# Summing the experts' output rows with TensorE diagonals instead of VectorE multiply-adds

## The chip, the cores and the metric

The kernel runs on one core of a Trainium2 chip. The metric is the device time of one execution in microseconds (us), lower is better. The kernel before takes 11505.73 us, the median of three runs (11464.73, 11505.73 and 11508.0). The profile and the trace come from one more execution, taken by the hardware profiler.

Engines are named as the profile names them: PE is TensorE's matmul, PEld its weight load, DVE is VectorE, ACT is ScalarE, POOL is GpSimd, SP is SyncE. A name such as SPq is that engine's instruction queue.

## The reference, cut to what matters

The model has two layers and 640 tokens of width 1024. Most of a layer (projections, four token mixers, a merge) isn't touched by the change. The last part of each layer, a product-key expert retrieval, is:

```python
def block(xb):                     # xb: tokens x 1024, after modulation
    qh = (xb @ wq).reshape(t, 8, 2, 128)
    s = einsum('thpd,hpnd->thpn', qh, keys)            # 8 heads x 2 x 128 scores
    sv, si = top_k(s, 16)
    cand = sv[:, :, 0, :, None] + sv[:, :, 1, None, :] # 16 x 16 sums for each head
    best, pos = top_k(cand, 16)
    e = the expert numbers of the 16 best, from si at pos
    g = softmax(best)
    act = gelu(einsum('thkd,td->thk', u_tab[e], xb))   # 128 dot products a token
    return einsum('thk,thkd->td', g * act, v_tab[e])   # 128 weighted rows a token
x = layer_norm(alpha * x + gate * y)
```

Each token picks 8 heads x 16 = 128 experts. For each it reads one row of 1024 floats of `u_tab` (dot product with the token) and one of `v_tab` (added to the output with a weight).

## The kernel before, in words

The 640 tokens are five tiles of 128. For each layer a stage for the first tile, a hardware loop over three more, and a stage for the last run `expert_stage` (lines 566 to 684), so there are ten of these stages in the program. All engines meet in a barrier between stages.

Inside a stage one token sits in each of the 128 partitions, and 256 gathers follow each other: 128 of `u_tab` rows (the **U half**), then 128 of `v_tab` rows (the **V half**). A gather is an indirect DMA that POOL issues (line 605); it brings 128 rows of 4 KB, 512 KB, into one of 16 slots of the tile `row`. POOL issues the gather for a slot when the row that was 16 earlier has been used (`s_used`). At the end of a stage, once the next tile's expert numbers are known (`route.s.idx`), POOL also issues the first 16 U gathers of the next tile, so each stage begins with 16 U rows there.

- U half: for each of 128 rows VectorE runs one multiply-and-sum of row and `h` (line 654), which gives one column of `hid`.
- Between the halves: GELU on `hid` (VectorE with one Tanh on ACT), times `g`, gives `wt`, 128 weights a token (lines 658 to 664).
- V half: for each of 128 rows VectorE multiplies the row by its weight and adds it to one of two sums (lines 672 and 675, with two sums in turn).
- End: the two sums are added (line 681), multiplied by `gate`, added to the scaled `x`, normalized (lines 552 to 560) and stored by SP.

While it does this, the stage also **routes the next tile** (class `Route`), except in a layer's last tile, which has none to route. PE computes its scores at the start of the stage, ACT copies them out of PSUM, and VectorE does the top-16 searches and the rest in 33 portions, written as a generator: 16 portions on key scores, one that forms the candidates, 8 searches of candidates, and 8 for the softmax's start, the expert numbers and the weights `g`. The order on VectorE is written out by hand: a portion is run ahead of each row n with n % 6 == 2 from row 20 on. That puts 18 portions in the U half and 15 in the V half.

SP loads at the start of a stage the expert numbers, then seven tiles for `s_in` (`x`, `shift`, `scale`, `gate`, `gamma`, `beta`, `g`), then the five of the route. VectorE's first instruction (line 641) waits for all seven.

PE does nothing in the experts but the route's 16 transposes and 16 products at the start of a stage.

Of the kernel before, what the change touches and what calls it, by code (L numbers as in the profile page):

```python
# [11 lines left out]
ALU = mybir.AluOpType  # L12
# [389 lines left out]
class Route:  # L402
# [37 lines left out]
    def tensor(self, pe):  # L440
        s = self.s
        pe.wait_ge(s.load, 16 * self.LOADS)
        for b in range(self.HP):
            t = pe.transpose(self.pt[:, b // 4, (b % 4) * P:(b % 4 + 1) * P], self.q[:, b, :], self.ident[:])  # L444
            if b % 4 == 3:
                t.then_inc(s.t, 1)
        for b in range(self.HP):
            if b % 4 == 0:
                pe.wait_ge(s.q, b // 4 + 1)
            mm = pe.matmul(self.ps[:, b // 4, (b % 4) * P:(b % 4 + 1) * P], self.qT[:, b, :], self.keys[:, b, :],  # L450
                           start=True, stop=True)
            if b % 4 == 3:
                mm.then_inc(s.mm, 1)

    def read_scores(self, act):
        s = self.s
        for b in range(4):
            act.wait_ge(s.t, b + 1)
            act.copy(self.qT[:, 4 * b:4 * b + 4, :].rearrange("p a b -> p (a b)"), self.pt[:, b, :]).then_inc(s.q, 1)
        for b in range(4):  # L460
            act.wait_ge(s.mm, b + 1)
            act.copy(self.sc[:, 4 * b:4 * b + 4, :].rearrange("p a b -> p (a b)"), self.ps[:, b, :]).then_inc(s.sc, 1)

    def exponentials(self, act):
        s = self.s
# [97 lines left out]
SLOTS = 16  # L563


def expert_stage(nc, e, l, i, row, s_rows, first, last):


# [3 lines left out]
    turn = l * TILES + i  # L572
    with Stage(nc, "expert") as st:
        x, h = st.sb("x", [P, D]), st.sb("h", [P, D])
        junk, sums = st.sb("junk", [P, 2, D]), st.sb("sums", [P, 2, D])
# [4 lines left out]
        s_idx, s_in, s_used, s_dve, s_cub, s_tanh, s_var, s_std, s_x, s_out = (  # L580
            st.sem(n) for n in ("idx", "in", "used", "dve", "cub", "tanh", "var", "std", "x", "out"))
        route = Route(st, e, l, i + 1) if route_next else None
        with nc.Block() as block:
            @block.sync
            def _(sp):
                sp.dma_start(idx[:], rows(e.EIDX, i * P)).then_inc(s_idx, 16)
                ld = Loads(sp, s_in)
                ld(x[:], rows(e.X, i * P))
                for buf, part in ((shift, 3), (scale, 4), (gate, 5)):
                    ld(buf[:], e.MOD[i, part * D:(part + 1) * D].partition_broadcast(P))  # L590
                ld(gamma[:], e.ln2_g[l].partition_broadcast(P))
                ld(beta[:], e.ln2_b[l].partition_broadcast(P))
                ld(g[:], rows(e.G, i * P))
                if route_next:
                    route.load(sp)
                    route.store(sp)
                sp.wait_ge(s_x, 1)
                sp.dma_start(rows(e.X, i * P), sums[:, 0, :]).then_inc(s_out, 16)
                sp.wait_ge(s_out, 16)

            @block.gpsimd
            def _(pool):
# [7 lines left out]
                pool.wait_ge(s_idx, 16)  # L610
                for n in range(0 if first else SLOTS, 2 * PICKS):
                    if n >= SLOTS:
                        pool.wait_ge(s_used, n - SLOTS + 1)
                    gather(n, idx)
                if route_next:
                    pool.wait_ge(route.s.idx, 1)
                    for n in range(SLOTS):
                        pool.wait_ge(s_used, 2 * PICKS - SLOTS + n + 1)
                        gather(n, route.idx)

            if route_next:
                @block.tensor
                def _(pe):
                    route.tensor(pe)

            @block.scalar
            def _(act):
                if route_next:
                    route.read_scores(act)
                act.wait_ge(s_cub, 1)  # L630
                act.activation(th[:], cub[:], ACT.Tanh, scale=0.7978845608028654).then_inc(s_tanh, 1)
                if route_next:
                    route.exponentials(act)
                act.wait_ge(s_var, 1)
                act.activation(mv[:, 3:4], mv[:, 2:3], ACT.Sqrt).then_inc(s_std, 1)

            @block.vector
            def _(dve):
                step = Chain(dve, s_dve)
                dve.wait_ge(s_in, 16 * 7)  # L640
# [3 lines left out]
                def arrived(n):  # L644
                    dve.wait_ge(s_rows[n % SLOTS], turn * (16 * per_tile) + 16 * (n // SLOTS + 1))
# [15 lines left out]
                step(dve.tensor_tensor(wt[:], hid[:], g[:], ALU.mult))  # L661
                dve.wait_ge(s_tanh, 1)
                step(dve.tensor_scalar(th[:], th[:], 0.5, 0.5, ALU.mult, ALU.add))
                step(dve.tensor_tensor(wt[:], wt[:], th[:], ALU.mult))
                for n in range(PICKS, 2 * PICKS):
                    if n % 6 == 2:
                        next(portions, None)
                    arrived(n)
                    k = n - PICKS
                    acc = sums[:, n % 2, :]  # L670
                    if k < 2:
                        ins = dve.tensor_scalar(acc, row[:, n % SLOTS, :], wt[:, k:k + 1], None, ALU.mult)
                    else:
                        dve.wait_ge(s_used, n - 1)  # L674
# [3 lines left out]
                assert next(portions, None) is None  # L678
                dve.wait_ge(s_used, 2 * PICKS)
                acc = sums[:, 0, :]  # L680
                step(dve.tensor_tensor(acc, acc, sums[:, 1, :], ALU.add))
                step(dve.tensor_tensor(acc, acc, gate[:], ALU.mult))
                step(dve.scalar_tensor_tensor(out=acc, in0=x[:], scalar=ALPHA, in1=acc, op0=ALU.mult, op1=ALU.add))  # L683
                norm_steps(dve, step, s_var, s_std, acc, stats, mv, gamma, beta).then_inc(s_x, 1)


def merge_stage(nc, e, l):
# [1677 lines left out]
```

## Time and profile before

| | us |
|---|---|
| median of three runs | 11505.73 |
| span of the profiled execution | 11569.3 |
| PE busy in the span | 4979.2 |
| DVE busy in the span | 6635.5 |
| POOL busy in the span | 4844.4 |
| ACT busy in the span | 1285.8 |

The profiled execution shows its span alone; its own device time isn't listed beside the runs. Its span lies 63.6 us above their median. Busy time is an average over stages of different kinds: the experts take two stretches of it, one for each layer, from 3740 to 5790 us and from 9498 to 11553 us.

### The profile page before, as it was taken

To read this page: it belongs to the slowest core of one execution; us is meant where nothing else is said; L and a number is where in the kernel's file an instruction comes from. 1 tells how busy PE (TensorE), PEld (TensorE's weight loads), DVE (VectorE), ACT (ScalarE), POOL (GpSimd) and SP (SyncE) were. 2 spreads that over 40 slices of the span, in tenths; PEclk is the share of its full clock that TensorE was granted. 3 is DMA by queue.
4 is the path that set the end of the run, shared out by engine and by line. 5 is a ranking of instruction groups with operands and counts; after the bars stand their busy time and mean duration, and the time that the engine had idled before them with its cause. 6 is when DMAs were issued, how large, how long until landed. Compare 5 with 4: busy or idle time off the path is not lost. (4 is left out here: it accounts for less than half of the span.)

```text
span 11569.3 us, 78677 instructions
## 1 busy us (share of the span) xinstructions
PE 4979.2 (43%) x26538; PEld 4019.4 (35%) x26538; DVE 6635.5 (57%) x8797; ACT 1285.8 (11%) x1948; POOL 4844.4 (42%) x3168
## 2 busy tenths in 40 slices
PE   6998354358684000000069983553586740000000
PEld 3886354348633000000038763443586330000000
DVE  3332534542235988988933325345422459889888
ACT  0002222221110000000000022222221100000000
POOL 1320424422102776776713204244231027767766
PEclk8995677667787555555589956776687875555555
DMA  4320211220132999998943302102202239999989
GB/s 156 126 104 27 86 53 33 82 85 27 66 126 93 341 328 331 338 325 329 374 154 120 106 31 80 58 29 86 81 27 100 93 130 323 330 332 342 329 325 359
DMA packets 627902, 1985.29 MB, mean 172 GB/s; under 512 B 73397, under 2 KB 97845, under 8 KB 620729
## 3 DMA queue, kind: packets, MB, share of 16 engines
q0 software_dynamic: 368640, 1342.34, 31.6%
q1 hardware_dynamic: 258922, 638.85, 15.3%
q8 instruction: 160, 2.62, 0.1%
q14 instruction: 180, 1.47, 0.0%
HBM read 1835.90 MB, written 151.36 MB: 172 GB/s over the span
## 5 line engine op out<-in xcount | busy, mean ns | idle before, releaser
L605 POOL DMA_INDIRECT experts_row<-in_peer_u,expert_idx x1152 | 1502.8, 1305 | 863.3 <-issue 346.7
L654 DVE CUSTOM_DVE_ANT_0 expert_junk<-experts_row,expert_h 128x1024 f32<-128x1024 f32 x1280 | 1519.1, 1224 | 127.8 <-DMA experts_row<-in_peer_u,expert_idx 85.5
L675 DVE SCALAR_TENSOR_TENSOR expert_sums<-experts_row,expert_wt,expert_sums 128x1024 f32<-128x1024 f32 x1260 | 1565.1, 1305 | 29.8 <-remote 10.8
L605 POOL DMA_INDIRECT experts_row<-in_peer_v,expert_idx x1280 | 1359.8, 1062 | 485.2 <-issue 372.3
L334 POOL TENSOR_TENSOR proj_wl<-proj_w,proj_wh 128x4096 fp32r<-128x4096 f32 (+1 forms) x56 | 499.6, 8921 | 2227.1 <-DVE proj_wh L382 2227.1
L444 PE MATMUL expert_pt<-expert_ident,expert_q 128*128 128x128 f32 x128 | 29.2, 422 | 2680.6 <-DMA expert_iota<-in_iota 2680.6
L444 PEld LDWEIGHTS expert_pt<-expert_ident,expert_q 128*128 128x128 f32 x128 | 26.1, 226 | 2682.2 <-DMA expert_iota<-in_iota 2682.2
L311 PE MATMUL proj_ps<-proj_wl,proj_hT 128*128 128x512 f32 (+1 forms) x2240 | 882.6, 394 | 97.3 <-POOL proj_wl L334 97.3
L311 PE MATMUL proj_ps<-proj_wh,proj_hT 128*128 128x512 f32 (+1 forms) x2240 | 881.7, 394 | 0.0
L311 PE MATMUL proj_ps<-proj_wh,proj_hTl 128*128 128x512 f32 (+1 forms) x2240 | 881.1, 393 | 0.0
L187 PE MATMUL mod_ps<-mod_w,mod_c_in 128*2 128x512 f32 x384 | 173.9, 611 | 834.1 <-DMA mod_w<-in_w_mod 834.1
L324 DVE COPY proj_o<-proj_ps 128x512 f32<-128x512 f32 (+1 forms) x112 | 76.8, 686 | 750.7 <-PE proj_ps L311 750.7
L311 PEld LDWEIGHTS proj_ps<-proj_wl,proj_hT 128*128 128x128 f32 x2240 | 422.9, 189 | 197.4 <-issue 98.8
L311 PEld LDWEIGHTS proj_ps<-proj_wh,proj_hT 128*128 128x128 f32 x2240 | 422.9, 189 | 98.7
L311 PEld LDWEIGHTS proj_ps<-proj_wh,proj_hTl 128*128 128x128 f32 x2240 | 422.8, 189 | 98.8
L2122 POOL TENSOR_TENSOR rw_lev<-rw_nm,rres_levels 128x1024 f32<-128x1024 f32 x140 | 357.0, 2566 | 198.2 <-PE rw_ps L2036 178.4
L378 DVE SCALAR_TENSOR_TENSOR proj_dist<-proj_w 128x2048 f32<-128x2048 f32 (+1 forms) x112 | 288.3, 2574 | 241.3 <-PE proj_ps L311 238.9
L1444 POOL TENSOR_TENSOR gdn_lev<-gdn_a,gres_levels 128x512 f32<-128x512 f32 x140 | 214.9, 1549 | 495.2 <-DVE gdn_a L1477 432.7
L1626 POOL TENSOR_TENSOR hg_kl<-hg_kT,hg_ex 128x1024 f32<-128x1024 f32 x70 | 194.4, 2782 | 516.9 <-ACT hg_ex L1664 516.5
L187 PEld LDWEIGHTS mod_ps<-mod_w,mod_c_in 128*2 128x2 f32 x384 | 31.8, 86 | 974.4 <-issue 946.0
L2156 DVE TENSOR_TENSOR rw_invT<-rw_invT,rw_ps 128x512 f32<-128x512 f32 x120 | 82.6, 688 | 492.7 <-PE rw_ps L2045 492.7
L2112 POOL TENSOR_TENSOR rw_kd<-rw_x,rw_dec 128x1024 f32<-128x1024 f32 x10 | 23.6, 2364 | 776.0 <-ACT rw_emid L2085 776.0
(486 smaller groups left out, 11775.5 us busy)
## 6 DMA issues: line engine op xcount, KB each, us to landing
proj_w<-in_w_in SPq DMA_DIRECT2D x46, 2048.0 KB, 9.8
mod_w<-in_w_mod SPq DMA_DIRECT2D x24, 2048.0 KB, 7.8
scratch_PR<-proj_o SPq DMA_DIRECT2D x46, 1024.0 KB, 5.3
rprep_xs<-scratch_PR SPq DMA_DIRECT2D x30, 928.0 KB, 13.7
gprep_xs<-scratch_PR SPq DMA_DIRECT2D x30, 768.0 KB, 7.8
scratch_RQ<-rprep_res SPq DMA_DIRECT2D x10, 2304.0 KB, 7.2
merge_gates<-scratch_PR SPq DMA_DIRECT2D x10, 2048.0 KB, 7.3
experts_row<-in_peer_v,expert_idx POOLq DMA_INDIRECT x1280
```

What stands on the lines that cost most here:

```text
L187: mm = pe.matmul(ps[0:2, j % 2, :], c_in[:, k, :], w[:, j % 2, k, :], start=(k == 0), stop=(k == KD - 1))
L311: mm = pe.matmul(ps[:, m, 0:width], ours[:, k, m * P:(m + 1) * P], theirs[:, b, k, 0:width], start=(k == 0 and n_product == 0), stop=(k == ...
L324: copy(o[:, b, m, 0:width], ps[:, m, 0:width]).then_inc(s, 1)
L334: pool.tensor_tensor(w_low[:, b, :, cols], w[:, b, :, cols], w_high[:, b, :, cols], ALU.subtract).then_inc(s_low, 1)
L378: dve.scalar_tensor_tensor(out=dist[:, :, cols], in0=w[:, b, blocks, cols], scalar=4097.0, in1=w[:, b, blocks, cols], op0=ALU.mult, op1=AL ...
L605: pool.indirect_dma_start(out=row[:, n % SLOTS, :], out_offset=None, in_=e.peer_u if n < PICKS else e.peer_v, in_offset=bass.IndirectOffse ...
L654: dve.tensor_tensor_reduce(junk[:, n % 2], row[:, n % SLOTS, :], h[:], 1.0, 0.0, ALU.mult, ALU.add, hid[:, n:n + 1]).then_inc(s_used, 1)
L675: ins = dve.scalar_tensor_tensor(out=acc, in0=row[:, n % SLOTS, :], scalar=wt[:, k:k + 1], in1=acc, op0=ALU.mult, op1=ALU.add)
L1444: pool.tensor_tensor(of_dir(lev[:, v % 2], d), of_dir(a, d), over4(r.levels[:, v, d, :]), ALU.mult).then_inc(sd[d].lev, 1)
L1626: pool.tensor_tensor(kl[:, v % 2], kT[:], ex[:, v % 2], ALU.mult).then_inc(s.kl, 1)
L2122: pool.tensor_tensor(of_dir(lev[:, v % 2], d), of_dir(nm, d), over8(r.levels[:, v, d, :]), ALU.mult).then_inc(sd[d].lev, 1)
L2156: dve.tensor_tensor(part, part, change, ALU.add).then_inc(sd[d].xt, 1)
```

## The change

In the V half the weighted sum moves to TensorE. For each k of 128, ACT multiplies an identity matrix by the column `wt[:, k]`, one weight for each partition, which gives a diagonal 128x128 matrix (four buffers, `diag`). PE multiplies this diagonal by the gathered row tile, in two halves of 512 columns, and accumulates all 128 in two banks of PSUM (`acc`). POOL's wait for a free slot of a V row is on PE's count (`s_mmused`). VectorE runs the rest of the routing in one go after `wt` is written, then waits for PE's last product and reads `acc` times `gate` from PSUM. In the U half a portion is run ahead of rows 22, 34, 46 and so on, which is 9 portions; 24 are left for the V half. The addition of two sums (line 681) is gone. SP loads an eighth tile (`eye`, 64 KB) that VectorE's first instruction also waits for. The route's exponential on ACT stands between the diagonals for k = 63 and k = 64. The route's PSUM tiles shrink from four banks each to two, used in turn. The stage has three more semaphores.

```diff
-        self.pt, self.ps = st.ps("pt", [P, 4, CHUNK]), st.ps("ps", [P, 4, CHUNK])
+        self.pt, self.ps = st.ps("pt", [P, 2, CHUNK]), st.ps("ps", [P, 2, CHUNK])
...
+DIAGS = 4
...
+        eye, diag = st.sb("eye", [P, P]), st.sb("diag", [P, DIAGS, P])
+        acc = st.ps("acc", [P, 2, CHUNK])
...
+        def row_free(eng, n):
+            if n >= PICKS:
+                eng.wait_ge(s_mmused, n - PICKS + 1)
+            else:
+                eng.wait_ge(s_used, n + 1)
...
+                ld(eye[:], e.ident)
...
-                        pool.wait_ge(s_used, n - SLOTS + 1)
+                        row_free(pool, n - SLOTS)
...
-            if route_next:
-                @block.tensor
-                def _(pe):
+            @block.tensor
+            def _(pe):
+                if route_next:
                     route.tensor(pe)
+                for k in range(PICKS):
+                    pe.wait_ge(s_diag, k + 1)
+                    arrived(pe, PICKS + k)
+                    for half in range(2):
+                        mm = pe.matmul(acc[:, half, :], diag[:, k % DIAGS, :],
+                                       row[:, (PICKS + k) % SLOTS, half * CHUNK:(half + 1) * CHUNK],
+                                       start=(k == 0), stop=(k == PICKS - 1))
+                    mm.then_inc(s_mmused, 1)
...
-                if route_next:
-                    route.exponentials(act)
+                act.wait_ge(s_wt, 1)
+                for k in range(PICKS):
+                    if route_next and k == PICKS // 2:
+                        route.exponentials(act)
+                    if k >= DIAGS:
+                        act.wait_ge(s_mmused, k + 1 - DIAGS)
+                    act.activation(diag[:, k % DIAGS, :], eye[:], ACT.Copy, scale=wt[:, k:k + 1])                       .then_inc(s_diag, 1)
...
-                    if n >= SLOTS and n % 6 == 2:
+                    if n >= SLOTS and (n - SLOTS) % 12 == 6:
                         next(portions, None)
...
-                step(dve.tensor_tensor(wt[:], wt[:], th[:], ALU.mult))
-                for n in range(PICKS, 2 * PICKS):
-                    if n % 6 == 2:
-                        next(portions, None)
-                    arrived(n)
-                    k = n - PICKS
-                    acc = sums[:, n % 2, :]
...
-                        ins = dve.scalar_tensor_tensor(out=acc, in0=row[:, n % SLOTS, :], scalar=wt[:, k:k + 1],
-                                                       in1=acc, op0=ALU.mult, op1=ALU.add)
-                    ins.then_inc(s_used, 1)
...
-                step(dve.tensor_tensor(acc, acc, sums[:, 1, :], ALU.add))
...
+                dve.tensor_tensor(wt[:], wt[:], th[:], ALU.mult).then_inc(s_wt, 1)
+                dve.wait_ge(s_wt, 1)
+                for _ in portions:
+                    pass
+                out = sums[:]
+                dve.wait_ge(s_mmused, PICKS)
+                step(dve.tensor_tensor(out, acc[:].rearrange("p a b -> p (a b)"), gate[:], ALU.mult))
```

## Rows read from the trace of the kernel before

**Rows 1.** The head of the page.

```profile
span 11569.3 us, 78677 instructions
```

**Rows 2.** The page's costliest groups: busy us, mean ns; idle before, releaser.

```profile
L605 POOL DMA_INDIRECT experts_row<-in_peer_u,expert_idx x1152 | 1502.8, 1305 | 863.3 <-issue 346.7
...
L675 DVE SCALAR_TENSOR_TENSOR expert_sums<-experts_row,expert_wt,expert_sums 128x1024 f32<-128x1024 f32 x1260 | 1565.1, 1305 | 29.8 <-remote 10.8
```

**Rows 3.** U halves of eight routing tiles: length, PE, PEld, DVE, ACT, POOL, PEclk, DMA, GB/s.

```profile
3739.90:3932.00 192.10, 7.56 (x48) 7.37 (x48) 180.92 (x393) 4.69 (x8) 155.31 (x118) 0.52 0.94 346
...
10772.50:10964.10 191.60, 8.15 (x48) 7.96 (x48) 181.42 (x393) 5.97 (x9) 154.47 (x116) 0.52 0.90 312
sum 1552.00, PE 61.66 PEld 59.95 DVE 1451.84 ACT 45.03 POOL 1248.38; mean PE 7.71 PEld 7.49 DVE 181.48 ACT 5.63 POOL 156.05
```

**Rows 4.** V halves of the same tiles, last U operation to last V operation.

```profile
3932.00:4132.20 200.20, 0.00 (x0) 0.00 (x0) 190.36 (x207) 1.90 (x3) 145.81 (x140) 0.50 0.96 359
...
10964.10:11163.70 199.60, 0.00 (x0) 0.00 (x0) 190.41 (x207) 1.90 (x3) 145.45 (x140) 0.50 0.96 361
sum 1593.40, PE 0.00 PEld 0.00 DVE 1523.37 ACT 15.21 POOL 1161.83; mean PE 0.00 PEld 0.00 DVE 190.42 ACT 1.90 POOL 145.23
```

**Rows 5.** The two tiles without routing, one a layer: U half, V half, twice.

```profile
5430.80:5608.80 178.00, 0.00 (x0) 0.00 (x0) 155.66 (x256) 0.00 (x0) 140.65 (x117) 0.50 0.93 336
5608.80:5781.00 172.20, 0.00 (x0) 0.00 (x0) 163.47 (x134) 1.59 (x2) 127.93 (x124) 0.50 0.99 384
11192.90:11381.80 188.90, 0.00 (x0) 0.00 (x0) 154.82 (x256) 0.00 (x0) 148.48 (x121) 0.50 0.91 330
11381.80:11543.60 161.80, 0.00 (x0) 0.00 (x0) 160.28 (x134) 1.59 (x2) 114.69 (x120) 0.50 0.99 393
```

**Rows 6.** TensorE's float32 products in the merge: minimum, median and maximum ns.

```profile
L779 PEld LDWEIGHTS merge_ps<-merge_wb,merge_yT x640: 186/190/338, 3177.0 to 9154.4; 128*128 128x128 f32 x160
L779 PE MATMUL merge_ps<-merge_wb,merge_yT x640: 592/592/1221, 3177.0 to 9154.8; 128*128 128x512 f32 x160
L832 DVE TENSOR_TENSOR merge_t<-merge_ps,merge_gate x20: 691/692/693, 3248.1 to 9191.9; 128x512 f32<-128x512 f32 x20
```

**Rows 7.** The same products in order of time: start us, us.

```profile
3189.57 18.19 PE L779 MATMUL merge_ps<-merge_wb,merge_yT 128*128 128x512 f32 x42
```

**Rows 8.** PE there by stretch: length, PE busy, PEclk, DMA, GB/s; then a projection's.

```profile
3177.00:3183.10 6.10, 6.09 (x7) 0.50 1.02 409
3183.10:3258.20 75.10, 70.36 (x186) 1.00 0.54 211
...
200.00:880.00 680.00, 664.89 (x2885) 538.31 (x2885) 239.33 (x141) 41.86 (x72) 205.07 (x23) 0.99 0.33 116
```

**Rows 9.** POOL and DVE in order of time in a U half, around one portion.

```profile
4701.03 1.99 POOL L605 DMA_INDIRECT experts_row<-in_peer_u,expert_idx  x1 [0.30 <-issue]
...
4703.27 0.29 DVE L476 MAX8 expert_sv<-expert_sc 128x8 f32<-128x128 f32 x1
4703.31 0.94 POOL L605 DMA_INDIRECT experts_row<-in_peer_u,expert_idx  x1 [0.30 <-issue]
...
4705.30 1.23 DVE L654 CUSTOM_DVE_ANT_0 expert_junk<-experts_row,expert_h 128x1024 f32<-128x1024 f32 x1 [0.23 <-DVE expert_si L480]
```

**Rows 10.** The same view, between the halves of a tile (its last U operation ends 4780.7).

```profile
4781.62 0.31 ACT L631 ACTIVATE expert_th<-expert_cub 128x128 f32<-128x128 f32 x1 [183.53 <-DVE expert_cub L660]
...
4782.29 0.29 DVE L664 TENSOR_TENSOR expert_wt<-expert_wt,expert_th 128x128 f32<-128x128 f32 x1
```

**Rows 11.** The same view, the end of that tile and the next one's loads.

```profile
4977.60 1.23 DVE L681 TENSOR_TENSOR expert_sums<-expert_sums 128x1024 f32<-128x1024 f32 x1
...
4996.70 0.60 SPq L103 DMA_DIRECT2D expert_g<-scratch_G  x1
4997.35 0.54 SPq L103 DMA_DIRECT2D expert_ident<-in_ident  x1
...
5005.20 1.23 DVE L641 TENSOR_TENSOR expert_h<-expert_x,expert_scale 128x1024 f32<-128x1024 f32 x1 [18.17 <-DMA expert_g<-scratch_G]
```

More of the change, by code:

```diff
@@ L442, in tensor @@
         pe.wait_ge(s.load, 16 * self.LOADS)
[L443 to L453, printed above, removed]
+        for g in range(4):
+            if g >= 2:
+                pe.wait_ge(s.q, g - 1)
+            for c in range(4):
+                t = pe.transpose(self.pt[:, g % 2, c * P:(c + 1) * P], self.q[:, 4 * g + c, :], self.ident[:])
+            t.then_inc(s.t, 1)
+        for g in range(4):
+            pe.wait_ge(s.q, g + 1)
+            if g >= 2:
+                pe.wait_ge(s.sc, g - 1)
+            for c in range(4):
+                b = 4 * g + c
+                mm = pe.matmul(self.ps[:, g % 2, c * P:(c + 1) * P], self.qT[:, b, :], self.keys[:, b, :],
+                               start=True, stop=True)
+            mm.then_inc(s.mm, 1)
     def read_scores(self, act):
         s = self.s
[L457 to L462, printed above, removed]
+        flat = lambda ap: ap.rearrange("p a b -> p (a b)")
+        for g in range(4):
+            act.wait_ge(s.t, g + 1)
+            act.copy(flat(self.qT[:, 4 * g:4 * g + 4, :]), self.pt[:, g % 2, :]).then_inc(s.q, 1)
+        for g in range(4):
+            act.wait_ge(s.mm, g + 1)
+            act.copy(flat(self.sc[:, 4 * g:4 * g + 4, :]), self.ps[:, g % 2, :]).then_inc(s.sc, 1)
     def exponentials(self, act):
@@ L574, in expert_stage @@
         x, h = st.sb("x", [P, D]), st.sb("h", [P, D])
-        junk, sums = st.sb("junk", [P, 2, D]), st.sb("sums", [P, 2, D])
+        junk, sums = st.sb("junk", [P, 2, D]), st.sb("sums", [P, D])
         shift, scale, gate, gamma, beta = (st.sb(n, [P, D]) for n in ("shift", "scale", "gate", "gamma", "beta"))
@@ L579, in expert_stage, with arrived @@
         stats, mv = st.sb("stats", [P, 2, 6]), st.sb("mv", [P, 5])
+        eye, diag = st.sb("eye", [P, P]), st.sb("diag", [P, DIAGS, P])
+        acc = st.ps("acc", [P, 2, CHUNK])
         s_idx, s_in, s_used, s_dve, s_cub, s_tanh, s_var, s_std, s_x, s_out = (
             st.sem(n) for n in ("idx", "in", "used", "dve", "cub", "tanh", "var", "std", "x", "out"))
+        s_wt, s_diag, s_mmused = st.sem("wt"), st.sem("diag"), st.sem("mmused")
         route = Route(st, e, l, i + 1) if route_next else None
+        def row_free(eng, n):
[3 more added lines that the diff above has]
+                eng.wait_ge(s_used, n + 1)
+        def arrived(eng, n):
+            eng.wait_ge(s_rows[n % SLOTS], turn * (16 * per_tile) + 16 * (n // SLOTS + 1))
         with nc.Block() as block:
@@ L597, in _ @@
                 sp.wait_ge(s_x, 1)
-                sp.dma_start(rows(e.X, i * P), sums[:, 0, :]).then_inc(s_out, 16)
+                sp.dma_start(rows(e.X, i * P), sums[:]).then_inc(s_out, 16)
                 sp.wait_ge(s_out, 16)
@@ L639, in _ @@
                 step = Chain(dve, s_dve)
-                dve.wait_ge(s_in, 16 * 7)
+                dve.wait_ge(s_in, 16 * 8)
                 step(dve.tensor_tensor(h[:], x[:], scale[:], ALU.mult))
                 step(dve.tensor_tensor(h[:], h[:], shift[:], ALU.add))
-                def arrived(n):
-                    dve.wait_ge(s_rows[n % SLOTS], turn * (16 * per_tile) + 16 * (n // SLOTS + 1))
                 portions = route.vector(dve) if route_next else iter(())
                 for n in range(PICKS):
-                    if n >= SLOTS and n % 6 == 2:
+                    if n >= SLOTS and (n - SLOTS) % 12 == 6:
                         next(portions, None)
-                    arrived(n)
+                    arrived(dve, n)
                     if n >= 2:
@@ L663, in _ @@
                 step(dve.tensor_scalar(th[:], th[:], 0.5, 0.5, ALU.mult, ALU.add))
-                step(dve.tensor_tensor(wt[:], wt[:], th[:], ALU.mult))
-                for n in range(PICKS, 2 * PICKS):
-                    if n % 6 == 2:
-                        next(portions, None)
-                    arrived(n)
-                    k = n - PICKS
-                    acc = sums[:, n % 2, :]
[L671 to L674, printed above, removed]
-                        ins = dve.scalar_tensor_tensor(out=acc, in0=row[:, n % SLOTS, :], scalar=wt[:, k:k + 1],
-                                                       in1=acc, op0=ALU.mult, op1=ALU.add)
-                    ins.then_inc(s_used, 1)
-                assert next(portions, None) is None
-                dve.wait_ge(s_used, 2 * PICKS)
-                acc = sums[:, 0, :]
-                step(dve.tensor_tensor(acc, acc, sums[:, 1, :], ALU.add))
-                step(dve.tensor_tensor(acc, acc, gate[:], ALU.mult))
-                step(dve.scalar_tensor_tensor(out=acc, in0=x[:], scalar=ALPHA, in1=acc, op0=ALU.mult, op1=ALU.add))
-                norm_steps(dve, step, s_var, s_std, acc, stats, mv, gamma, beta).then_inc(s_x, 1)
+                dve.tensor_tensor(wt[:], wt[:], th[:], ALU.mult).then_inc(s_wt, 1)
[5 more added lines that the diff above has]
+                step(dve.tensor_tensor(out, acc[:].rearrange("p a b -> p (a b)"), gate[:], ALU.mult))
+                step(dve.scalar_tensor_tensor(out=out, in0=x[:], scalar=ALPHA, in1=out, op0=ALU.mult, op1=ALU.add))
+                norm_steps(dve, step, s_var, s_std, out, stats, mv, gamma, beta).then_inc(s_x, 1)
 def merge_stage(nc, e, l):
```

3 lines of the change are left out of this document (2 added, 1 removed).

## The prediction

> **What bounds the kernel now.** I read the page first, then the windows of the ten expert stages half by half, then single instructions in order of time. The experts are two stretches of about 2055 us, some 4,110 of the span of 11569.3 us [rows 1]; nothing else is touched. POOL's gathers and VectorE's 1,260 multiply-adds of 1305 ns stand at the top of the groups [rows 2], so the question is which of them each half waits for.
>
> The U half of a routing tile takes 1552.0 / 8 = 194.0 us, with VectorE busy 181.5 and POOL 156.1 [rows 3]. POOL needs 0.30 us more between two gathers [rows 2, 9], some 35 us for the 117 gathers, so POOL too is occupied for about 191 of the 194 us: both engines are near full. The two tiles without routing tell them apart: 18 portions fewer for VectorE, and the half still takes 178.0 and 188.9 us, with VectorE idle for 22 and 34 us of it [rows 5]. So gathers set the pace as soon as VectorE has less to do.
>
> The V half of a routing tile takes 1593.4 / 8 = 199.2 us, with VectorE busy for 190.4 [rows 4]. Here VectorE sets the end. Without routing the half takes 172.2 and 161.8 us [rows 5], and the DMA engines show a share of 0.99 at 384 and 393 GB/s: there VectorE and the DMA are about level. Per row the V half costs 199.2 / 128 = 1.56 us with routing and 1.26 to 1.35 without. The change replaces VectorE's part of that by TensorE's, so TensorE's price for a row decides.
>
> **The V half after.** A row is two products of 128x128 by 128x512 in float32. The merge has the same shape. Its line makes 16 blocks x 2 halves x 10 tiles = 320 products, and the trace holds 640 MATMULs [rows 6]: two for each product, so a row is four. At the full level of the clock (granted 1.00, 2.4 GHz) 42 of them in unbroken succession took 18.19 us, 0.433 us each, weight loads of 0.190 us hidden [rows 6, 7]. The 592 ns of a single MATMUL includes its latency and isn't the pace. A row then costs 4 x 0.433 = 1.73 us, and 128 rows 221.7 us. This is already more than the 199.2 us of the whole half today.
>
> PE is idle in the U half but for the route, so it begins at the low level. In the merge it began at a granted 0.50 (1.2 GHz), and the first 7 MATMULs took 6.10 us before 1.00 was granted [rows 8], 0.871 us each; against 7 x 0.433 = 3.03 us that loses 3.1 us a tile. Between 0 and twice that are the bounds. I take 3.1, since the work is the same and as dense. Once at 1.00 it stayed there while PE was kept busy, 0.99 over 680 us of a projection [rows 8].
>
> Around it: from the last U operation to `wt` 1.9 us [rows 10], unchanged; the first diagonal 0.31 us on ACT (the Tanh of the same 128x128 shape [rows 10]) and about 0.6 for three handovers, an estimate of about the size of the idle 0.23 us behind a dependent step [rows 9]. The half becomes 1.9 + 0.9 + 221.7 + 3.1 = **227.6 us**. Against the windows: eight tiles 8 x 227.6 - 1593.4 = +227.4 us, and the two without routing 2 x 227.6 - 334.0 = +121.2. Together **+349**.
>
> What I cost at nothing in this half, and what hides it: VectorE's 24 portions (15 of them cost 190.4 - 161.9 = 28.5 us of busy time today [rows 4, 5], so 24 need about 46 of 228 us); ACT's other 127 diagonals, 0.31 us each against 1.73 a row, four ahead of PE (6.9 us), so the exponential between diagonals 63 and 64 doesn't reach PE either; VectorE's last portion waits for that exponential, until about 64 x 1.73 + 6 = 117 us, which leaves 110. POOL waits on PE's count for each slot, with the next tile's 16 U gathers queued behind; it needs 0.94 + 0.30 = 1.24 us a gather beside other work [rows 9], under 1.73, and 16 slots are 28 us ahead. If TensorE were faster, gathers would be late next. SP's stores of the route wait for VectorE as before; the store of `x` queued behind them is later than both.
>
> **The U half after.** Nine portions leave it. One takes 4705.30 - 4703.27 = 2.0 us [rows 9], so VectorE alone would give back 18 us. But gathers set the pace then. Bounds: nothing, and 194.0 - 178.0 = 16.0 us, the shorter half without any portion [rows 3, 5]; a loss is excluded, since both halves without portions are shorter. All 18 portions are worth 10.6 us on the mean of the two, nine of them half of that if it is even, more if they fit in VectorE's idle 22 to 34 us. I take 7 us, 8 x 7 = **-56**.
>
> A gather that is issued beside U operations took 1.99 us, one beside a top-16 search 0.94 [rows 9]. The Trainium skill (SBUF — State Buffer, "Who interferes with whom") has a rule for that: a VectorE instruction with two SBUF inputs contends with a GpSimd instruction that reads SBUF, and the one that comes second is blocked. By that rule portions are POOL's free moments, taking them out gives the half nothing, and the sum would be 56 us higher. The trace agrees for the single gather, but the two tiles without portions were faster, not equal, so I keep 7.
>
> **The ends.** The addition of two sums goes, 1.25 us with its step (1.23 us busy [rows 11]); the `gate` product now reads PSUM, at most two reads of 0.692 us for 512 columns [rows 6] against 1.23, +0.15: -1.1 x 10 = **-11**. The eighth load stands behind `g` on SP's queue, and VectorE's first instruction ended its wait on the last of the seven, 8.5 us after SP issued it [rows 11]. The next issue comes 0.65 us later [rows 11], so I take +0.65 x 10 = **+6.5**, between 0 (64 KB beside 3.2 MB) and twice that. The route's five loads move back by the same and are first needed 20 rows later. PSUM tiles used in turn delay the scores by a few copies, before row 22 needs them. Three more semaphores to clear are under 0.5 us a stage, an estimate from the 5 us in which a stage ends.
>
> **Sum.** +349 - 11 + 6.5 - 56 = +289 us on the profiled execution, 11569.3 to 11858. That span lies 63.6 us above the median of the runs, so I put the difference on the median: 11505.7 + 289 = **11795 us**, 2.5% slower.
>
> **Rivals.**
> - *Weight loads exposed.* Each row begins behind two waits (diagonal, gather), where the merge in its run of 42 met one every 8 MATMULs. If the first load of a row can't be taken ahead of the products before it, a row costs 0.190 us more: 24.3 x 10 = +243, 12038 us. It decides where a wait is met late. Against it: the waits are met four diagonals and 16 rows ahead, and in the projection, which waits every 24 MATMULs, PE was busy for 664.9 of 680 us [rows 8]. Chance 0.10.
> - *The clock stays low.* 512 MATMULs at 0.871 us are 446 us, +224 on each half: 14040 us. Against it: the merge's rise after 6.1 us [rows 8]. A row at 1.73 us is slower than a gather, so PE shouldn't run dry and fall back. Chance 0.03.
> - *The other side: two MATMULs for a row, not four.* A row at 0.87 us would put the V half on the gathers: 140 of 0.524 MB at 393 GB/s [rows 4, 5] are 187 us, -12 x 8 = -98, nothing on the two tiles without routing, and with the other terms -98 - 11 + 6.5 - 56 = -158: 11347 us. It decides below about 1.46 us a row. Against it stands the count of 640 for 320 products. Chance 0.05.
> - *The V half keeps its length*, because something in it that isn't seen pays TensorE's 28 us back, or the sum isn't done as the diff says: 11506 us, chance 0.03. I find no row for it; the U half alone would have to shrink by 44 us, and with no portions at all it shrank by 16 at most.
>
> **Numbers.** The forecast itself has 0.79. Its bounds: low, the U half at 178.0 (-72), no time at the low level (-31) and the load free (-6.5), 11685; high, no gain in the U half (+56), twice the load's price and the semaphores (+11), and the 63.6 us of the profiled execution in proportion in the experts, shorter halves to start from (+23), 11885. I put the range at 11680 to 11960, which reaches half of the way from there to 12038, since the first rival's loads may be exposed on some rows alone. Outside lie the other rivals and the full first one. A measurement of this kernel can tell about 0.5%, 57 us, from no change. Faster: 0.05 (two MATMULs). Same: 0.03. Slower: 0.92.
>
> **What would show it.** In the profile after: 5,120 MATMULs in the experts' sum, 0.43 us apart, PEclk at 1.00 in V halves but for their first 6 us, DMA share down to about 0.8, VectorE waiting for PE at the end of each V half for some 110 us, V halves of 228 us in all ten tiles alike, U halves near 187. A U half under 175, a V half under 210, or PE with gaps at each row makes the prediction wrong at that step.

## The result, and the profile after

The change makes the kernel slower: 11894.94 us, the median of four runs (11886.21 to 11902.05), against 11498.85 us for four runs before (11464.73 to 11508.0). The ratio is 1.0351, 95% interval 1.0333 to 1.0369. The forecast was 11795 us, range 11680 to 11960.

The page of the kernel after has TensorE's new products at the top (columns as in [rows 2]).

```profile
span 11891.4 us, 88983 instructions
...
L651 PE MATMUL expert_acc<-experts_row,expert_diag 128*128 128x512 f32 x5120 | 2222.3, 597 | 1892.9 <-ACT expert_diag L669 1892.9
...
L627 POOL DMA_INDIRECT experts_row<-in_peer_u,expert_idx x1152 | 1507.6, 1309 | 860.6 <-issue 347.8
L687 DVE CUSTOM_DVE_ANT_0 expert_junk<-experts_row,expert_h 128x1024 f32<-128x1024 f32 x1280 | 1530.7, 1225 | 241.3 <-DMA experts_row<-in_peer_u,expert_idx 223.4
...
L703 DVE TENSOR_TENSOR expert_sums<-expert_acc,expert_gate 128x1024 f32<-128x1024 f32 x10 | 12.2, 1225 | 1368.3 <-PE expert_acc L651 1368.3
```

The 1,260 multiply-adds of [rows 2] are gone. In their place stand 5,120 MATMULs, and VectorE waits 1368 us for TensorE at the ten ends (L703). The gathers of U rows take 1309 ns each, 1305 before: nothing there got faster.

The windows of the kernel after show the halves: U halves of the eight routing tiles, then their V halves (up to VectorE's first read of the sum), then both halves of the two tiles without routing. Columns are as in [rows 3].

```profile
3745.50:3938.00 192.50, 7.62 (x48) 7.03 (x48) 167.63 (x328) 4.69 (x8) 155.91 (x121) 0.52 0.95 346
...
11013.20:11204.70 191.50, 8.65 (x48) 8.07 (x48) 166.94 (x328) 4.69 (x8) 154.39 (x116) 0.52 0.90 313
sum 1549.70, PE 64.36 PEld 59.70 DVE 1338.93 ACT 37.49 POOL 1252.63; mean PE 8.04 PEld 7.46 DVE 167.37 ACT 4.69 POOL 156.58
...
3938.00:4163.40 225.40, 222.82 (x512) 98.48 (x512) 50.78 (x144) 52.83 (x131) 135.06 (x139) 0.98 0.90 325
...
11204.70:11430.90 226.20, 222.26 (x512) 98.26 (x512) 50.81 (x146) 54.11 (x132) 136.29 (x140) 0.98 0.90 325
sum 1806.30, PE 1777.38 PEld 785.81 DVE 406.64 ACT 430.39 POOL 1085.83; mean PE 222.17 PEld 98.23 DVE 50.83 ACT 53.80 POOL 135.73
...
5541.40:5708.90 167.50, 0.00 (x0) 0.00 (x0) 155.80 (x256) 0.00 (x0) 129.81 (x118) 0.50 0.95 358
5708.90:5935.30 226.40, 222.48 (x512) 98.32 (x512) 1.54 (x7) 53.91 (x131) 115.07 (x123) 0.98 0.80 292
11459.30:11641.30 182.00, 0.00 (x0) 0.00 (x0) 155.60 (x256) 0.00 (x0) 144.62 (x117) 0.50 0.92 329
11641.30:11867.70 226.40, 222.45 (x512) 98.31 (x512) 1.57 (x8) 53.92 (x131) 116.03 (x124) 0.98 0.81 292
```

Where the time came from, profile against profile (11891.4 - 11569.3 = +322 us): V halves of routing tiles 1806.3 - 1593.4 = +213 [rows 4], V halves of the other two 452.8 - 334.0 = +119 [rows 5]. The U halves of routing tiles, 1549.7 against 1552.0 [rows 3], gave nothing back, though VectorE's busy time in them fell from 181.5 to 167.4 us each. All V halves are alike now, 225 to 227 us with PE busy for 222 of them: one engine sets them.

### The profile page after: what moved, and what is told of

Same layout as the page of the kernel before. It is cut to its first block and busy times, and to the rows that moved or that the text cites. A ratio compares the mean times of both kernels' runs of the same rounds, so it can differ in the third digit from the quotient of the medians.

```text
span 11891.4 us, 88983 instructions
## 1 busy us (share of the span) xinstructions
PE 7222.5 (61%) x31658; PEld 5028.7 (42%) x31658; DVE 5067.7 (43%) x7507; ACT 1795.4 (15%) x3228; POOL 4740.8 (40%) x3168
## 3 DMA queue, kind: packets, MB, share of 16 engines
q0 software_dynamic: 368640, 1342.34, 31.4%
## 5 line engine op out<-in xcount | busy, mean ns | idle before, releaser
L651 PE MATMUL expert_acc<-experts_row,expert_diag 128*128 128x512 f32 x5120 | 2222.3, 597 | 1892.9 <-ACT expert_diag L669 1892.9
L651 PEld LDWEIGHTS expert_acc<-experts_row,expert_diag 128*128 128x128 f32 x5120 | 982.5, 192 | 3127.6 <-issue 3127.6
L627 POOL DMA_INDIRECT experts_row<-in_peer_u,expert_idx x1152 | 1507.6, 1309 | 860.6 <-issue 347.8
L687 DVE CUSTOM_DVE_ANT_0 expert_junk<-experts_row,expert_h 128x1024 f32<-128x1024 f32 x1280 | 1530.7, 1225 | 241.3 <-DMA experts_row<-in_peer_u,expert_idx 223.4
L627 POOL DMA_INDIRECT experts_row<-in_peer_v,expert_idx x1280 | 1251.9, 978 | 806.2 <-PE expert_acc L651 672.0
L669 ACT ACTIVATE expert_diag<-expert_eye,expert_wt 128x128 f32<-128x128 f32 x1280 | 510.4, 401 | 1658.8 <-PE expert_acc L651 1651.8
L703 DVE TENSOR_TENSOR expert_sums<-expert_acc,expert_gate 128x1024 f32<-128x1024 f32 x10 | 12.2, 1225 | 1368.3 <-PE expert_acc L651 1368.3
L324 ACT COPY proj_o<-proj_ps 128x512 f32<-128x512 f32 (+1 forms) x168 | 97.8, 582 | 1955.7 <-PE proj_ps L311 1955.7
L1145 POOL TENSOR_TENSOR gprep_xs<-gprep_xs,gprep_cw 128x1536 f32<-128x1536 f32 x10 | 36.9, 3689 | 688.1 <-DMA gprep_rope<-in_rope 683.1
```

The costliest lines, as they stand in the source:

```text
L324: copy(o[:, b, m, 0:width], ps[:, m, 0:width]).then_inc(s, 1)
L627: pool.indirect_dma_start(out=row[:, n % SLOTS, :], out_offset=None, in_=e.peer_u if n < PICKS else e.peer_v, in_offset=bass.IndirectOffse ...
L651: mm = pe.matmul(acc[:, half, :], diag[:, k % DIAGS, :], row[:, (PICKS + k) % SLOTS, half * CHUNK:(half + 1) * CHUNK], start=(k == 0), sto ...
L669: act.activation(diag[:, k % DIAGS, :], eye[:], ACT.Copy, scale=wt[:, k:k + 1]) .then_inc(s_diag, 1)
L1145: step(pool.tensor_tensor(xs[:, 1, :], xs[:, 1, :], cw[:, 1, :], ALU.mult))
```

## The experiments

After is 11894.9 us throughout. Ratios are against the kernel before, run on the same chip beside them (11498.75 us for the first four kernels, 11509.16 us for the others). Windows are always the U halves or V halves of the eight routing tiles, of which the sum line is shown. V halves here run from the last U operation to VectorE's product with `gate`, so they hold the addition of two sums where a kernel has one; by this measure those of [rows 4] are 1.25 us longer, 200.4 us.

**The kernel before, once more.** No edit.

> The kernel before, unchanged, for a second profile. Theory A (the profiled execution of before, span 11569.3 us, was a slow one by chance or by its chip): this span lies near the median of the runs, 11500 us, and the halves of its routing tiles are shorter than 194.0 and 199.2 us by 3 to 4 us each. Theory B (a profile costs before some 60 us that it doesn't cost after): the span is again near 11570 us while the time of the same execution is near 11500 us.

Its time was 11545.89 us with a span of 11544.1. So a profiled execution's span and time agree within 2 us, and theory B is out. Theory A is half right: this time, too, lies above the median of the runs, by 47 us, and the U halves are only 1 us shorter (193.0 us), but the V halves are shorter by more than expected. The sum line of its V halves:

```profile
sum 1552.80, PE 0.00 PEld 0.00 DVE 1533.57 ACT 15.21 POOL 1163.47; mean PE 0.00 PEld 0.00 DVE 191.70 ACT 1.90 POOL 145.43
```

They are 1552.8 / 8 = 194.1 us each, where the first profile had 200.4 us [rows 4]. VectorE is busy for 191.7 of them. So the V halves of the first profile are 6.3 us longer than those of a second execution of the same kernel, and a measure of the change from them is too small by about that. What lengthened them there isn't settled.

**No portion in the U half.** All 33 portions run in the V half.

```diff
-                    if n >= SLOTS and (n - SLOTS) % 12 == 6:
-                        next(portions, None)
```

> After, with all 33 portions of the routing in the V half and none in the U half (nothing else changed). Theory A (VectorE's portions cost the U half time, half by half): the U halves of the eight routing tiles fall from 193.8 us toward those of the two tiles without routing, 167.5 and 182.0 us, so by 10 to 20 us each, 80 to 160 us in all. Theory B (the U half is set by POOL's gathers, which are held up by U operations whether portions stand between them or not): the U halves stay within 3 us of 193.8 us and the time within 0.3% of after. V halves stay at 225 to 227 us under both, since VectorE needs about 65 of these for 33 portions.

Measured: 11725.34 us, ratio 1.0195 (1.0173 to 1.0218), 170 us below after. Sum lines of its U halves and V halves, and its group of U gathers:

```profile
sum 1385.70, PE 62.02 PEld 57.35 DVE 1246.82 ACT 37.27 POOL 1084.38; mean PE 7.75 PEld 7.17 DVE 155.85 ACT 4.66 POOL 135.55
...
sum 1804.10, PE 1775.26 PEld 783.76 DVE 526.76 ACT 430.32 POOL 1075.69; mean PE 221.91 PEld 97.97 DVE 65.84 ACT 53.79 POOL 134.46
...
L627 POOL DMA_INDIRECT experts_row<-in_peer_u,expert_idx x1152 | 1336.2, 1160 | 858.9 <-issue 347.7 <-DMA expert_idx<-scratch_EIDX 267.0 <-DVE expert_hid L685 244.1
```

U halves fall from 193.7 to 173.2 us. That is theory A's size. V halves don't move, though VectorE does 15 us more in them: the routing is fully covered there. But the gather itself got shorter, 1309 to 1160 ns, which theory A has no place for.

**Eighteen portions in the U half**, as before the change.

```diff
-                    if n >= SLOTS and (n - SLOTS) % 12 == 6:
+                    if n >= SLOTS and n % 6 == 2:
```

> After, with 18 portions of the routing in the U half, ahead of every sixth row as in the kernel before, and 15 in the V half. With 9 the U halves took 193.8 us, with none 173.1. Theory A (U halves are set by gathers held up behind U operations that run back to back, and one portion in twelve rows is enough to put VectorE behind): a further nine portions cost little, U halves at 192 to 200 us, the time within 0.5% of after. Theory B (each portion adds its 2 us to the half): U halves at 210 us or more, the time 130 us or more above after.

Measured: 11880.3 us, ratio 1.0315 (1.0293 to 1.0337), 15 us below after, which isn't clear of the runs' spread. The sum line of its U halves:

```profile
sum 1550.20, PE 64.59 PEld 59.91 DVE 1452.11 ACT 37.53 POOL 1253.52; mean PE 8.07 PEld 7.49 DVE 181.51 ACT 4.69 POOL 156.69
```

193.8 us with 18 portions, 193.7 with 9, 173.2 with none. VectorE's work differs by 14 us between the first two and the half doesn't. POOL's time is the same in both, 156.7 and 156.6 us. So the half follows the gathers, and portions act on it only through them.

**The token tile in PSUM.** The second operand of each U operation is taken out of SBUF.

```diff
-        x, h = st.sb("x", [P, D]), st.sb("h", [P, D])
+        x, h = st.sb("x", [P, D]), st.ps("h", [P, D])
```

> After, with the modulated token tile h in PSUM instead of SBUF, so that each U operation reads one operand from SBUF and one from PSUM. Theory A (a U operation with two SBUF operands holds up POOL's gather): gathers beside U operations fall from up to 1.99 us to 0.94 us, U halves fall to what VectorE or the DMA engines allow, 165 to 175 us, and the time falls by 150 to 300 us below after. Theory B (gathers are slow in the U half for another reason, the DMA engines or their rings): the gathers' times and the U halves stay within 3 us, the time within 0.3% of after.

Measured: 11603.1 us, ratio 1.0093 (1.0071 to 1.0115), 292 us below after. First instructions in order of time from a U half of after, then from this kernel, its sum line of U halves, and its group of U gathers:

```profile
5199.34 1.22 DVE L687 CUSTOM_DVE_ANT_0 expert_junk<-experts_row,expert_h 128x1024 f32<-128x1024 f32 x1
...
5200.49 1.22 DVE L687 CUSTOM_DVE_ANT_0 expert_junk<-experts_row,expert_h 128x1024 f32<-128x1024 f32 x1
5200.53 1.98 POOL L627 DMA_INDIRECT experts_row<-in_peer_u,expert_idx  x1 [0.31 <-issue]
...
5202.82 1.31 POOL L627 DMA_INDIRECT experts_row<-in_peer_u,expert_idx  x1 [0.30 <-issue]
```

```profile
5030.74 1.21 DVE L687 CUSTOM_DVE_ANT_0 expert_junk<-experts_row,expert_h 128x1024 f32<-128x1024 f32 x1
5031.51 0.93 POOL L627 DMA_INDIRECT experts_row<-in_peer_u,expert_idx  x1 [0.30 <-issue]
...
5031.88 1.22 DVE L687 CUSTOM_DVE_ANT_0 expert_junk<-experts_row,expert_h 128x1024 f32<-128x1024 f32 x1
5032.75 0.94 POOL L627 DMA_INDIRECT experts_row<-in_peer_u,expert_idx  x1 [0.31 <-issue]
...
sum 1304.30, PE 62.85 PEld 58.16 DVE 1290.86 ACT 37.38 POOL 947.12; mean PE 7.86 PEld 7.27 DVE 161.36 ACT 4.67 POOL 118.39
...
L627 POOL DMA_INDIRECT experts_row<-in_peer_u,expert_idx x1152 | 1080.7, 938 | 887.3 <-DVE expert_hid L687 383.8 <-DMA expert_idx<-scratch_EIDX 266.7 <-issue 236.8
```

The same gathers beside the same operations take 938 ns instead of 1309, and the U half is 163.0 us with VectorE busy for 161.4: VectorE's own time, with nothing else on the path. POOL now waits for VectorE (383.8 us), and VectorE no longer for rows. This settles the U half: a U operation with both operands in SBUF holds up the gather that is issued beside it. The Trainium skill (SBUF — State Buffer, "Who interferes with whom") states this of VectorE instructions with two SBUF inputs and GpSimd instructions that read SBUF; the runs agree for this operation, 1309 against 938 ns.

**The kernel before with the token tile in PSUM.** The same line, with the route's PSUM tiles cut to two banks as in the change; the sum stays on VectorE.

```diff
-        x, h = st.sb("x", [P, D]), st.sb("h", [P, D])
+        x, h = st.sb("x", [P, D]), st.ps("h", [P, D])
...
-        self.pt, self.ps = st.ps("pt", [P, 4, CHUNK]), st.ps("ps", [P, 4, CHUNK])
+        self.pt, self.ps = st.ps("pt", [P, 2, CHUNK]), st.ps("ps", [P, 2, CHUNK])
```

> The kernel before with h in PSUM, and the route's PSUM tiles of two banks as after has them, to make room; the sum stays on VectorE. If a U operation's second SBUF operand is what holds the gathers, U halves of routing tiles fall from 193 us to what VectorE needs with 18 portions, 147 + 18 x 2.0 = 183 us at most and 180 at least, those of the two other tiles to 154 us; V halves stay at 194 to 199 us; the time falls by 90 to 170 us below before. If not, the time stays within 0.3% of before.

Measured: 11351.91 us, ratio 0.9858 (0.984 to 0.9876), 157 us below before. Sum lines of U halves and V halves:

```profile
sum 1453.20, PE 62.26 PEld 57.61 DVE 1422.90 ACT 45.17 POOL 964.90; mean PE 7.78 PEld 7.20 DVE 177.86 ACT 5.65 POOL 120.61
...
sum 1547.00, PE 0.00 PEld 0.00 DVE 1527.71 ACT 15.21 POOL 1101.44; mean PE 0.00 PEld 0.00 DVE 190.96 ACT 1.90 POOL 137.68
```

U halves are 181.7 us, V halves 193.4, VectorE busy for 178 and 191 of them. Both halves now follow VectorE. With the gathers free on both sides the change costs 11603.1 - 11351.9 = 251 us, though its U halves hold nine portions fewer.

**Half the sum.** One product of 512 columns a row instead of two; the other 512 columns of the output are left out but for the first row.

```diff
-                    for half in range(2):
+                    for half in range(1 if k else 2):
...
-                                       start=(k == 0), stop=(k == PICKS - 1))
+                                       start=(k == 0), stop=(k == PICKS - 1 or half == 1))
```

> After, with the second half of the 512-column products left out but for the first row, so two MATMULs a row in place of four (the second 512 columns of the experts' output are left out of the sum). Theory A (four MATMULs of 0.43 us a row set the V half): with 0.87 us a row, TensorE is no longer its bound and the gathers are; V halves of the eight routing tiles fall from 225.8 us to 170 to 190 us, those of the two others to 160 to 175 us, and the time falls by 400 to 550 us to below before. Theory B (waits or handovers of the row, the diagonal or the slots set the pace): V halves fall by less than half of TensorE's 111 us saved and stay above 205 us.

Measured: 11426.46 us, ratio 0.9936 (0.9915 to 0.9957), 468 us below after. The sum line of its V halves with one window of them, the waits in that window (us in total, times, longest), and the DMA issues at the end of a stage, first of this kernel and then of after:

```profile
4749.50:4918.90 169.40, 141.27 (x258) 41.17 (x258) 50.81 (x146) 54.14 (x132) 129.43 (x132) 0.97 1.01 396
...
sum 1365.60, PE 1132.07 PEld 324.57 DVE 406.35 ACT 430.57 POOL 1042.33; mean PE 141.51 PEld 40.57 DVE 50.79 ACT 53.82 POOL 130.29
...
POOL experts_row L627 <- issue: 31.4, 103, 0.3
...
PE expert_acc L651 <- DMA experts_row<-in_peer_v,expert_idx: 23.5, 102, 1.4
POOL experts_row L627 <- PE expert_acc L651: 8.8, 29, 0.3
...
4927.25 0.33 SPq L620 DMA_DIRECT2D scratch_X<-expert_sums  x1
...
4929.46 0.94 POOL L627 DMA_INDIRECT experts_row<-in_peer_u,expert_ridx  x1 [0.30 <-issue]
...
4944.59 0.35 SPq L607 DMA_DIRECT2D expert_idx<-scratch_EIDX  x1
```

```profile
5070.82 0.33 SPq L620 DMA_DIRECT2D scratch_X<-expert_sums  x1
5076.39 0.35 SPq L607 DMA_DIRECT2D expert_idx<-scratch_EIDX  x1
```

V halves fall from 225.8 to 170.7 us: the count of MATMULs had set them. What sets them now is the arrival of rows, for which PE waits 102 times in this half. Two things are level behind that, and no run separates them: the DMA engines, at a share of 1.01 and 396 GB/s, and POOL, which issues a gather as soon as the one before is done (busy for 129.4 us, idle for 31.4 + 8.8 us and never longer than 0.3 us, together the whole half). Part of the gain is lost again at the end of a stage. POOL is still issuing the next tile's first gathers when SP stores `x`, and from that store to the next stage's first load 17.3 us pass instead of 5.6.

**Rows shared out.** Of each four V rows TensorE takes three and VectorE the fourth, which it adds up in SBUF; one portion runs ahead of each of VectorE's rows; a last addition joins the sums.

```diff
+SHARE, EARLY = 4, 0
+def on_dve(k):
+    return k % SHARE == SHARE - 1
...
-                for k in range(PICKS):
-                    pe.wait_ge(s_diag, k + 1)
+                for j, k in enumerate(ours):
+                    pe.wait_ge(s_diag, j + 1)
...
-                for _ in portions:
-                    pass
+                for c, k in enumerate(k for k in range(PICKS) if on_dve(k)):
+                    next(portions, None)
...
+                        ins = dve.scalar_tensor_tensor(out=out, in0=row[:, n % SLOTS, :], scalar=wt[:, k:k + 1],
+                                                       in1=out, op0=ALU.mult, op1=ALU.add)
...
+                step(dve.tensor_tensor(out, acc[:].rearrange("p a b -> p (a b)"), out, ALU.add))
```

> After, with the V rows shared out: of each four, three to TensorE's diagonals and the fourth to VectorE's multiply-add in SBUF, with one portion of the routing ahead of each of these; one addition more at the end. Theory A (TensorE's 1.72 us a row is the V half's only bound): 96 rows take 165 us, the V halves fall from 225.8 to 170 to 180 us, the stage's end grows by up to 13 us as with half the sum, since gathers then are late; the time falls to 11420 to 11520 us, about level with before. Theory B (moving rows between engines costs more in handovers): V halves above 190 us, the time above 11600 us.

Measured: 11488.85 us, ratio 0.9986 (0.9974 to 0.9998), level with before. Sum lines of U halves and V halves:

```profile
sum 1562.40, PE 65.92 PEld 61.26 DVE 1338.02 ACT 37.53 POOL 1266.51; mean PE 8.24 PEld 7.66 DVE 167.25 ACT 4.69 POOL 158.31
...
sum 1417.70, PE 1353.28 PEld 582.17 DVE 724.14 ACT 327.72 POOL 1099.60; mean PE 169.16 PEld 72.77 DVE 90.52 ACT 40.97 POOL 137.45
```

V halves are 177.2 us with the whole sum computed, 16.9 us under the 194.1 of the second profile of before. U halves are unchanged at 195.3, and VectorE waits 274.4 us for the loads at its ten starts against 192.2 in after, so the stages' ends grow again, by 10 us at each of the eight that follow a routing tile. That and V halves 6 us longer than half the sum's leave it level with before.

**Both.** Rows shared out, `h` in PSUM, no portion in the U half (two ahead of each of VectorE's first twelve V rows), the route's exponential ahead of the 57th diagonal instead of the 65th, and ACT's wait for the identity behind the Tanh. The lines on `SHARE` are against the run before, the others against after.

```diff
-        x, h = st.sb("x", [P, D]), st.sb("h", [P, D])
+        x, h = st.sb("x", [P, D]), st.ps("h", [P, D])
...
-SHARE, EARLY = 4, 0
+SHARE, EARLY = 4, 12
...
-                act.wait_ge(s_in, 16 * 8)
                 act.wait_ge(s_cub, 1)
                 act.activation(th[:], cub[:], ACT.Tanh, scale=0.7978845608028654).then_inc(s_tanh, 1)
+                act.wait_ge(s_in, 16 * 8)
...
-                    if n >= SLOTS and (n - SLOTS) % 12 == 6:
-                        next(portions, None)
```

> After, with h in PSUM, the V rows shared out three to one between TensorE and VectorE, all 33 portions in the V half, and ACT's wait for the identity moved behind the Tanh so that its table is loaded early. If U halves are free of the held gathers and V halves free of TensorE's bound: U halves at 150 to 158 us, V halves at 168 to 180 us, the stage's end up to 13 us longer, and a time of 11000 to 11150 us, 3 to 4.3% under before. If the gathers' own pace takes the gain back (POOL's 1.24 us each, or the DMA engines at 390 GB/s, which is 1.34 us each), 256 gathers take 318 to 344 us of a stage that leaves them some 335, and the time stays above 11200 us.

Measured: 11045.27 us, ratio 0.9597 (0.9583 to 0.9611): faster than both kernels, by 464 us than before and 850 us than after. Sum lines of U halves and V halves, with one window of the latter, and instructions in order of time between two halves:

```profile
sum 1250.40, PE 62.98 PEld 58.33 DVE 1213.55 ACT 45.23 POOL 927.59; mean PE 7.87 PEld 7.29 DVE 151.69 ACT 5.65 POOL 115.95
...
4607.10:4778.70 171.60, 167.45 (x384) 73.82 (x384) 105.96 (x251) 39.99 (x99) 132.50 (x128) 0.98 1.02 403
sum 1372.00, PE 1339.33 PEld 590.50 DVE 846.69 ACT 319.95 POOL 1045.12; mean PE 167.42 PEld 73.81 DVE 105.84 ACT 39.99 POOL 130.64
...
4605.90 1.22 DVE L695 CUSTOM_DVE_ANT_0 expert_junk<-experts_row,expert_h 128x1024 f32<-128x1024 f32 x1
...
4608.94 0.29 DVE L705 TENSOR_TENSOR expert_wt<-expert_wt,expert_th 128x128 f32<-128x128 f32 x1
```

U halves 156.3 us, V halves 171.5. In the V half PE is busy for 167 us and the DMA engines show a share of 1.02 at 403 GB/s, and POOL, with 0.30 us ahead of each of its 128 gathers, is occupied for 132.5 + 38.4 = 171 us: the three are level now. Several edits were made at once here; what each of them gave wasn't measured.

## Why the prediction was right, and where it was off

**The V half, right.** Forecast 227.6 us, measured 225.8 on the mean. The price of a MATMUL carried over from the merge: behind the first microseconds, 508 of them take 217.4 us, 0.428 us each. The windows of PE in one V half of after:

```profile
5291.60:5294.40 2.80, 2.70 (x3) 1.18 (x4) 2.51 (x12) 0.78 (x3) 2.19 (x3) 0.50 0.97 348
5294.40:5511.80 217.40, 217.40 (x508) 96.53 (x507) 46.26 (x124) 51.24 (x126) 131.02 (x135) 1.00 0.90 328
```

The 0.433 us taken from [rows 7] had the end of the last MATMUL in it: 41 x 0.428 + 0.592 = 18.1 us. The granted clock rose here after 2.8 us of work and stayed at 1.00 (2.4 GHz) to the end. In the other V halves it rose later; the latest is shown first below:

```profile
4394.50:4400.10 5.60, 5.55 (x7) 2.46 (x8) 5.05 (x25) 1.12 (x4) 4.38 (x5) 0.50 0.99 396
4400.10:4617.40 217.30, 217.26 (x506) 96.00 (x505) 43.68 (x112) 50.87 (x125) 127.68 (x132) 1.00 0.90 322
```

So the 6.1 us taken from [rows 8] were a little more than any V half needed. One sign was missed: the DMA share of routing tiles is 0.90, where about 0.8 was forecast; the other two tiles show 0.80. Half the sum shows that the count of MATMULs is the cause: half of them, and the half ends at the next bound.

**The U half, the step that failed.** The forecast took 7 us off each of eight, -56 us, on the argument that nine portions are worth something between nothing and the 16 us of a tile without any. Measured: 1549.7 - 1552.0 = -2 us. Portions don't cost the half their own time. It follows the gathers, and these are slowed by U operations: VectorE's freed 14 us a tile became waiting for rows, 223.4 us in all (the U operations' group above) against 85.5 in the same group of before, with gathers as long as before, 1309 against 1305 ns [rows 2]. That group of before:

```profile
L654 DVE CUSTOM_DVE_ANT_0 expert_junk<-experts_row,expert_h 128x1024 f32<-128x1024 f32 x1280 | 1519.1, 1224 | 127.8 <-DMA experts_row<-in_peer_u,expert_idx 85.5
```

The bound of nothing was the value to take. The Trainium skill's rule that I weighed in the prediction and set aside gives just that for nine portions. It isn't the whole: taken as "portions are POOL's free moments" it would have no gain for none at all, and there the half fell by 20 us. A reading that fits all three counts is that after a portion rows have piled up, so U operations run back to back and a gather among them takes up to 1.98 us; with no portion VectorE waits for each row and the gather goes on in its pauses (1160 ns). That reading was not tested further than the counts and the run with `h` in PSUM.

**The base, and some luck.** Profile against profile the sum was 33 us low, 322 against 289. The U halves of routing tiles are +54 of that and the rest of the program, which the change doesn't touch, +15; against them stand the V halves with -17 and the U halves of the two tiles without routing with another -17 (349.5 against 366.9 us [rows 5], where nothing was forecast). The ends came out as forecast, at -5. The other part of the miss is the base: the sum was made against the profiled execution and put on the median unchanged, and that execution's span was 70 us above the median of 11498.85, while after's was level with its own. The medians differ by 396 us, 74 more than the profiles. The second profile of before shows V halves shorter by 6.3 us, 8 x 6.3 = 50 us in all; but its own time is 47 us above the median too, so what makes up the rest isn't known.

The bounds of the sum reached 11885 us, with no gain in the U half and 23 us for the profiled execution among them. The measured 11894.94 lies above that. It is inside the range only because this was stretched to 11960 for weight loads exposed on some rows, and none were: that is luck.

**The ends.** VectorE's product with `gate` takes 1225 ns from PSUM (L703), no more than from SBUF, so the +0.15 us was wrong and the -1.25 right. The eighth load delays VectorE by 0.6 to 0.9 us a tile (192.2 us of waiting at ten starts in after, 186.4 and 183.6 in the two profiles of before; 0.65 was taken). One term was missing: ACT loads the Tanh's table (1.28 us) only when `hid` is ready, since a wait for the identity now stands ahead of it, and `wt` is written 3.3 us after the last U operation in eight tiles of ten instead of 1.9. The last run bears this out: with that wait behind the Tanh, `wt` is written 2.1 us after the last U operation (4607.12 to 4609.23). Instructions in order of time between the halves of after:

```profile
5288.81 1.28 ACT L662 ACT_TABLE_LOAD   x1 [184.97 <-DVE expert_cub L693]
...
5290.10 0.31 ACT L662 ACTIVATE expert_th<-expert_cub 128x128 f32<-128x128 f32 x1
...
5290.78 0.29 DVE L697 TENSOR_TENSOR expert_wt<-expert_wt,expert_th 128x128 f32<-128x128 f32 x1
...
5513.13 1.23 DVE L703 TENSOR_TENSOR expert_sums<-expert_acc,expert_gate 128x1024 f32<-128x1024 f32 x1 [115.25 <-PE expert_acc L651]
```

VectorE waited 115 us for PE at the end of this V half; 110 were forecast.

**The rivals.** Exposed weight loads: no, 0.428 us a MATMUL leaves no room for them. The clock at its low level: no. Two MATMULs a row didn't happen, but half the sum ran that case: 11426 us where 11347 was worked out. Its V halves were shorter than the 187 us given (170.7, since fewer bytes fall into them than I counted), and the U halves and the stage's end longer. A V half that keeps its length: no.

## What to carry to other kernels

Before work moves from a busy engine to an idle one, price the receiver per item at its own pace: here 1.56 us a row on VectorE with its routing (1.51 by the second profile) against 1.71 on TensorE in float32, so the move lost. Moving three rows in four left the time as it was, and was part of a kernel faster by 464 us once the gathers were free. Time freed on an engine is worth nothing where another paces the stage; look at what the freed engine waits for next. Where GpSimd's gathers run beside VectorE, look at the gather's own duration next to each kind of VectorE operation, and try one operand in PSUM.

## What the runs showed of the hardware

- Moving one operand of a 128x1024 VectorE operation from SBUF to PSUM left its own time as it was (1225 to 1217 ns) and took the gather beside it from 1309 to 938 ns, worth 292 us in after and 157 us in before.
- The multiply-add of the V rows also reads two SBUF tiles, and yet V gathers in before, nearly all of them issued beside it or a portion, took 1062 ns on the mean, against 1305 for U gathers [rows 2]. Why it holds gathers up so much less than the U operation isn't settled here.
- The DMA engines of one core moved gathered rows of 4 KB at 396 and 403 GB/s, at a share of 1.01 and 1.02, in V halves where POOL issued gathers without a longer pause than 0.3 us (half the sum) or nearly so (both).
